# Attention output projection: the last four weight units also multiplied in plain f32, and their operand copied out once

**Profile.** The page is one execution under the profiler, slowest core; times in us unless marked ns, Lnnn a source line. Parts: engine busy times, 40 slices in busy tenths (PEclk is TensorE's granted clock), DMA queues, the critical chain, the costliest instruction groups (busy, mean ns, idle before and its releaser), DMA issues.

```text
span 972.8 us, 13280 instructions; the slowest of 8 cores (968.4 to 972.8 us)
## 1 busy us (share of the span) xinstructions
PE 955.4 (98%) x5407; PEld 919.6 (95%) x5407; DVE 569.7 (59%) x798; ACT 480.4 (49%) x686; POOL 0.9 (0%) x8
## 2 busy tenths in 40 slices
PE   8999999999999999999999999999999999999997
PEld 8999999999999999999999999999999998778785
DVE  5965454654545565562578455654332457887886
ACT  5765442454524454352454455444221334779875
POOL 0000000000000000000000000000000000000000
PEclk9999999999999999999999999999999999999999
DMA  8533333244232353351430444446332347079995
GB/s 271 184 93 131 109 102 108 66 130 130 87 108 66 109 170 112 108 173 44 132 130 1 130 151 133 150 132 202 122 130 87 108 134 227 18 231 331 325 326 191
DMA packets 37788, 138.46 MB, mean 142 GB/s; under 512 B 4704, under 2 KB 4832, under 8 KB 37216
## 3 DMA queue, kind: packets, MB, share of 16 engines
q1 hardware_dynamic: 37440, 137.06, 44.1%
q10 hardware_dynamic: 288, 0.55, 0.2%
HBM read 137.07 MB, written 0.52 MB: 141 GB/s over the span
## 4 chain that ended last, share of the span: by engine, by line
PE 83%; DMA 7%; DVE 6%; ACT 4%; issue 0%; DVEq 0%; ACTq 0%; SPq 0%
PE bank L716 26%; PE bank L718 26%; PE bank L717 26%; DMA w_raw<-in_w_units 3%; DMA w_late<-in_w_units 2%; DVE w_cut_lo L1435 1%; DVE w_cut_lo L1436 1%; ACT h_rest_hi L1182 1%; DMA y<-in_x_win 1%; PE bank L1077 1%; ACT w_cut_hi L1171 1%; PE bank L870 1%; ACT s_t L1340 0%; PE bank L741 0%; PE bank L819 0%
## 5 line engine op out<-in xcount | busy, mean ns | idle before, releaser
L1435 DVE TENSOR_TENSOR w_cut_lo<-w_raw,w_cut_hi 128x1024 fp32r<-128x1024 f32 x127 | 154.9, 1225 | 99.9 <-ACT w_cut_hi L1171 99.7
L1171 ACT ACTIVATE w_cut_hi<-w_raw 128x1024 fp32r<-128x1024 f32 x127 | 132.7, 1051 | 51.5 <-PE bank L718 41.4
L716 PE MATMUL bank<-h_win_hi,w_cut_hi 128*128 128x384 f32 x224 | 75.9, 339 | 0.0
L717 PE MATMUL bank<-h_win_lo,w_cut_hi 128*128 128x384 f32 x224 | 75.4, 337 | 0.0
L718 PE MATMUL bank<-h_win_hi,w_cut_lo 128*128 128x384 f32 x224 | 75.4, 337 | 0.0
L716 PE MATMUL bank<-aT_hi,w_cut_hi 128*128 128x384 f32 x216 | 72.9, 337 | 0.0
L717 PE MATMUL bank<-aT_lo,w_cut_hi 128*128 128x384 f32 x216 | 72.8, 337 | 0.0
L718 PE MATMUL bank<-aT_hi,w_cut_lo 128*128 128x384 f32 x216 | 72.8, 337 | 0.0
L716 PE MATMUL bank<-hT_hi,w_cut_hi 128*128 128x384 f32 x180 | 60.9, 338 | 0.4 <-DVE hT_lo L1436 0.4
L718 PE MATMUL bank<-hT_hi,w_cut_lo 128*128 128x384 f32 x180 | 60.5, 336 | 0.0
L717 PE MATMUL bank<-hT_lo,w_cut_hi 128*128 128x384 f32 x180 | 60.5, 336 | 0.0
(11 more groups left out here) (366 smaller groups left out, 2637.3 us busy)
## 6 DMA issues: line engine op xcount, KB each, us to landing
w_raw<-in_w_units SPq DMA_DIRECT2D x167, 512.0 KB, 3.9
w_late<-in_w_units SPq DMA_DIRECT2D x45, 512.0 KB, 10.6
w_raw<-in_x_units SPq DMA_DIRECT2D x32, 512.0 KB, 3.8
x_rest_in<-in_x_rest SPq DMA_DIRECT2D x2, 1280.0 KB, 16.6
y<-in_x_win SPq DMA_DIRECT2D x4, 384.0 KB, 9.8
dist<-in_dist SPq DMA_DIRECT2D x1, 1536.0 KB, 22.5
x_res<-in_x_win SPq DMA_DIRECT2D x1, 1536.0 KB, 10.4
q_scale<-in_q_scale SPq DMA_DIRECT2D x1, 512.0 KB, 10.7
```

Of the source, the lines that this page charges most:

```text
L716: pe.matmul(dst, stat[0], mov[0], start=first, stop=False)
L717: pe.matmul(dst, stat[0], mov[1], start=False, stop=False)
L1171: act.activation(unit(u, slice(None))[0], raw(u), ACT.Copy, scale=1.0 if scale is None else scale) \
L1435: return dve.tensor_tensor(dst, src, hi.bitcast(f32), ALU.subtract)
```

**Starting point.**

| | before |
|---|---|
| time, median of 3 runs | 982.41 us (981.46 to 983.24) |
| the profiled execution's own time | 974.65 us |
| its span on the slowest core | 972.8 us |
| spans of the 8 cores | 968.4 to 972.8 us |
| TensorE matmul busy | 955.4 us (98%) |
| VectorE / ScalarE busy | 569.7 us (59%) / 480.4 us (49%) |
| DMA, mean over the span | 138.46 MB, 142 GB/s |
| granted TensorE clock, by core | 0.996 to 1.0 |

**Computes.**

```python
for layer in range(2):
    h = rms_norm(x, g_pre_mix[layer])
    h = retention_mixer(h, ...) if layer == 0 else windowed_gqa_mixer(h, w_in_attn, w_out_attn, sink)
    x = x + rms_norm(h, g_post_mix[layer])
    h = squared_relu_mlp(rms_norm(x, g_pre_mlp[layer]), w_up[layer], w_down[layer])
    x = x + rms_norm(h, g_post_mlp[layer])

# the end of windowed_gqa_mixer: 16 heads of 64, so out is 1024 x 1024 and w_out 1024 x 1024, all f32
probs = jax.nn.softmax(jnp.concatenate([scores, sink_col], axis=-1), axis=-1)[..., :-1]
out = jnp.einsum('bnhgqk,bnkhd->bnqhgd', probs.astype(vb.dtype), vb)
return out.reshape(B, S, nq) @ w_out
```

**Patch.** All eight AO units are now plain. The operand `at_full` becomes the whole 1024 x 128 block in f32, and ScalarE copies each PV bank out into it once. The cuts of AO 4 to 7 on ScalarE and VectorE are gone, and so are VectorE's two subtractions that made `atT_lo`. The raw slots of AO 4 to 7 are now released by TensorE's reading instead of by the cut.

```diff
-RAW, WS, PLAIN_UNITS, AHEAD = 4, 4, 4, 5
+RAW, WS, PLAIN_UNITS, AHEAD = 4, 4, KT, 5
...
 ACT_ORDER
-    *scored(2), *turned(0), *turned(1), ("PV", 0), *scored(3), ("PV", 1), *cuts("AO", (4,)), *cuts("AO", (5,)),
-    *turned(2), *turned(3), ("PV", 2), *cuts("AO", (6,)), *cuts("AO", (7,)), *cuts("UP1", (0, 0)), ("PV", 3),
-    *cuts("UP1", (0, 1)), *cuts("UP1", (0, 2)), *both("AO", 2), *cuts("UP1", (0, 3)), *both("HT", 2)]
+    *scored(2), *turned(0), *turned(1), ("PV", 0), *scored(3), ("PV", 1), *turned(2), *turned(3), ("PV", 2),
+    *cuts("UP1", (0, 0)), ("PV", 3), *cuts("UP1", (0, 1)), *cuts("UP1", (0, 2)), *both("AO", 2),
+    *cuts("UP1", (0, 3)), *both("HT", 2)]
...
 DVE_ORDER: the same four cuts left out
...
-    at_full = sb("at_full", [P, KT // 2, P], f32, operand0)
-    atT = pair("atT", [P, KT // 2, P], operand0 + 2 * D)
+    at_full = sb("at_full", [P, KT, P], f32, operand0)
...
             def load(u):
-                if before in PLAIN:
+                if before in READ_MIDWAY and before in PLAIN:
                     sp.wait_ge(unit_read, READ_MIDWAY.index(before) + 1)
+                elif before in PLAIN:
+                    job_ended(sp, LAST_JOB[before])
                 elif before is not None:
                     await_cut(sp, before)
...
-                stream(n, lambda b: at_full[:, b, :] if b < KT // 2 else cut(atT, b - KT // 2), lambda b: None, KT, some)
+                stream(n, lambda b: at_full[:, b, :], lambda b: None, KT, some)
...
 ScalarE, attn_out
-                if g < 2:
-                    act.activation(at_full[rows, :, :], whole, ACT.Copy).then_inc(evacuated[BANK[n]], 1)
-                else:
-                    act.activation(atT[0][rows, :, :], whole, ACT.Copy).then_inc(at_hi, 1)
+                act.activation(at_full[rows, part(g // 2, GROUP), :], whole, ACT.Copy).then_inc(evacuated[BANK[n]], 1)
...
 VectorE: attn_out
-                if g < 2:
-                    return
-                dve.wait_ge(at_hi, g - 1)
-                hi, lo = (t[rows, :, :] for t in atT)
-                minus(lo, bank(n)[rows, :].rearrange("p (j t) -> p j t", j=GROUP), hi) \
-                    .then_inc(evacuated[BANK[n]], 1)
```

More of the change, by code:

```diff
@@ L336 @@
     *cuts("AQ", (1, 3)), ("QT", 0), *both("AV", 3), ("AQ", 1), *scored(0), *scored(1), ("QT", 1), ("NORM", 0),
[L337 to L340, removed]
+    *scored(2), ("NORM", 1), *turned(0), *scored(3), *turned(1), ("NORM", 2), ("NORM", 3), *turned(2), *turned(3),
+    ("PV", 2), ("PV", 3), *cuts("UP1", (0, 0)), *cuts("UP1", (0, 1)), *cuts("UP1", (0, 2)), *both("AO", 2),
+    *both("HT", 2), *cuts("UP1", (0, 3))]
 def last_turns(order):
@@ L1685, in turn_probs @@
                 bank_rest(n, lo, hi)
-            def attn_out(n, g):
-                rows = slice(HD * (g % 2), HD * (g % 2) + HD)
-                if g < 2:
-                    return
-                dve.wait_ge(at_hi, g - 1)
-                hi, lo = (t[rows, :, :] for t in atT)
-                minus(lo, bank(n)[rows, :].rearrange("p (j t) -> p j t", j=GROUP), hi) \
-                    .then_inc(evacuated[BANK[n]], 1)
             def normed(n, use, ready):
@@ L1720, in turn_x @@
             def turn_x(n, half):
-                dve.wait_ge(at_hi, 2 + half + 1)
+                dve.wait_ge(at_hi, half + 1)
                 hi, lo = (t[:, part(half, 4), :] for t in h1T)
@@ L1748, in _ @@
                    "UP": hidden, "DOWN": down, "AK": attn_keys, "XT": lambda n, half: None, "AQ": attn_queries,
-                   "QT": turn_queries, "AV": attn_values, "SC": attn_scores, "PT": turn_probs, "PV": attn_out,
+                   "QT": turn_queries, "AV": attn_values, "SC": attn_scores, "PT": turn_probs, "PV": lambda n, g: None,
                    "AO": attn_project, "HT": turn_x, "UP1": lambda n, q, half: None if q or half else residual_factor(),
```

**Estimate beforehand.** The prediction took the weight loads to pace the kernel from 870 us, DMA share 1.00 to 1.02. Nearly all of TensorE's 2.3 us saving would be given back, leaving 981.9 us, range 979.8 to 983.4.

**After the run.** About level: a run takes 0.24% more time than it did.

| | before | after |
|---|---|---|
| median | 982.45 us (9 runs) | 985.14 us (9 runs) |
| ratio | | 1.0024, 95% interval 1.0014 to 1.0034 |
| the profiled execution's own time, its span | 974.65, 972.8 us | 985.14, 983.4 us |
| granted TensorE clock, by core | 0.996 to 1.0 | 0.972 to 0.983 |

The change made the kernel slower, by 2.7 us between the medians and by 2.4 us in the ratio, whose interval runs from 1.4 to 3.3 us. In some executions of every kernel the cores of a die are granted less of the clock and take longer, and the ratio leaves out one such execution of each kernel (1084.37 and 1008.44 us). The two traces are 10.6 us apart, four times the 2.7 us, because they aren't of equal executions: that of before lies 7.8 us under its own median, at full clock. So the difference of the spans isn't the change's cost.

A forecast was written before the change was run, and what follows sets the result against it.

The forecast's parts named there:

- the size of a plain f32 matmul: AO 4 to 7 on TensorE: 0.43 us each, eight take 3.44 us against 5.71 us, so AO ends about 2.3 us earlier.
- The second term, the later release of the slots: Next four loads wait for TensorE's reading of AO 4 to 7, until about 863.3 us; the queue shouldn't run dry.
- the prediction's own way to the other side: Later slot release opens a gap in the load stream or costs queue depth: 2.5 us later, 984.9 us; slower 0.08.
- What follows is paced by the loads, so TensorE's share is given back: From 870 us DMA engines are full; TensorE starting UP1 2.3 us sooner waits 2.3 us longer for weights.
- nothing ahead of the reading of AO 3 moved: The load stream starts at 859.81 us, when AO 3 has been read; nothing ahead of that point moves.
- the cuts and subtractions taken off ScalarE and VectorE: In AO, the removed work of ScalarE and VectorE releases nothing that TensorE waited for.

**Why the prediction was wrong.**

**The step that failed: the size of a plain f32 matmul.** The prediction read four rows in 1.72 us as four matmuls of 0.43 us, and made eight plain matmuls 3.44 us, a saving of 2.3 us. In the program a unit is two matmuls, one for each half of 512 columns, and each leaves two rows; one takes 0.86 us. The eight take 6.88 us, against 5.71 us for the 24 fp32r matmuls that they replace: 1.17 us more, not 2.3 us less. The page could have told: 24 matmuls gone and 8 added should have lowered the count of 5407 by 16, and it fell by 8, to 5399. Ahead of the result the same check was open on AO 3, the last unit that was plain already, whose two matmuls stood as x4. The Trainium skill says, in "FP8 and Floating Point Precision", section TensorE Precision Notes, that true FP32 is four passes through the array. The traces here have 3.7 times as long for it: 0.86 us against 0.23 us for one fp32r matmul of the same 512 columns, so three fp32r matmuls are the cheaper form by 19%.

**The main cause of the measured outcome** is this longer block on TensorE. From the first plain matmul to the turning of the tokens it took 21.8 us in place of 20.7 us. With plain f32 put in alone, the weight slots still being released early, a die's mean span grew by 0.9 ± 0.2 us at full clock. Ten extra fp32r matmuls at the end of the kernel before's projection, 2.33 us with no plain f32 added, cost 1.6 ± 0.2 us, about the same share of their length, so it's the length that counts, and not the number format.

**The second term, the later release of the slots.** The prediction let TensorE free a unit every 0.87 us or so, faster than the 1.58 us of a load, and so found no gap. It frees one every 1.72 us. The five loads that had gone out within 3.65 us took 7.19 us in the trace of after. The later release without the longer block (three fp32r matmuls on other tensors in place of each plain one, the cuts left out; 5.83 us for the five loads) cost 0.6 ± 0.2 us. This was the prediction's own way to the other side; it put it at 2.5 us, and it's a quarter of that. Its two statements on it don't fit together: by its release times the fifth load goes out at 863.3 us, where it went out at 863.46 us before, and yet it is called 2.5 us late (and of these times 862.9 us should be 862.4 us, at 0.87 us a unit). Measured, the fifth came 3.5 us later than it had. Together with the first term it makes 1.5 us, and the whole change measured again gave +1.5 ± 0.2 us at full clock and +1.5 ± 0.5 us on a die at 0.97.

**What is left open.** The first measurement gave 2.7 us by the medians, 2.4 us by the ratio (1.4 to 3.3). The 1.5 us lie within that interval. They are of the mean span of a die at full clock; in the slowest core's time no later comparison told the kernels apart (ratio 1.0004, 0.9974 to 1.0034). The remaining 0.9 to 1.2 us may be the uncertainty of two medians, or the chip, where every execution of after had a mean clock under 0.99 on both dies; the clocks of before in those runs aren't known. This wasn't settled.

**"What follows is paced by the loads, so TensorE's share is given back": the premise held, the conclusion didn't.** The DMA share of 1.0 behind 870 us was real, and loads held back by up to 5.7 us cost 3.6 us at full clock. But some 70% of TensorE's extra time arrived too, at full clock, because the loads themselves wait for TensorE's end. Behind the projection VectorE first finishes the turned tokens and then cuts ten units of the up projection (UP1) in a row. Those cuts free the slots of the ninth load behind the reading of AO 3 and of those after it. With ten extra matmuls the tenth load went out 28.1 us after the first plain matmul where it had gone out after 25.8 us, and with the whole change after 26.9 us. The prediction took a later end of the projection to mean only less waiting for weights. A real saving would have moved these loads forward by the same way; that most of it would have arrived is an inference, as no run here made the block shorter than before by more than 0.2 us, and none moved the cuts ahead of the turned tokens.

TensorE isn't far behind as a pacer: 60 loads are 95 us, and the 64 units x 1.40 us = 90 us of matmuls, with the transposes between them. Where a core was at 0.81 from about 875 us to the end, in the trace with the loads held back, the stretch from the first matmul of UP1 to the end took 110 to 114 us against 105 and 107 us on the two cores at full clock, so there TensorE is the pacer. With the whole change the stretch took 102.4 to 103.1 us at a clock of 0.91 to 0.92 and 101.1 to 104.9 us at 0.98 to 1.00, so that much clock cost nothing there.

**Right:** nothing ahead of the reading of AO 3 moved by the change (at full clock the first plain matmul starts between 846 and 851 us with and without it), and the cuts and subtractions taken off ScalarE and VectorE released 0.2 us at most.

**A theory that fell, on the two chips where both kernels' clocks are known:** that the burst of plain f32 lowers the clock. After the burst the trace of after showed 0.81 for up to 30 us on end, where that of before had 1.00 as far as 960 us. On one chip the two kernels were granted the same: 0.9697 and 0.9701 on one die, 0.9446 and 0.9447 on the other; and on another chip core 0 went through the same burst and the 40 us behind it at 1.00, and 18 of 24 dies ran the changed kernel above 0.99, against 31 of 58 without the change.

**What to carry to other kernels.**

Ahead of taking an instruction's time from a trace, divide by the number of instructions in the program and not by the rows; a plain f32 matmul has two rows. Plain f32 costs more on TensorE than the three fp32r products that replace it (0.86 against 0.70 us at 512 columns), so what it saves must be work on the other engines that something waits for. A DMA share of 1.0 doesn't mean that the loads wait for nothing: look at what each load waits for. Here TensorE's end starts VectorE's cuts and the cuts free the slots, so a delay of TensorE arrives as a delay of the loads.

**What the runs showed of the hardware.**

The granted clock had a third level: 0.81 of 2.4 GHz, neither 1.2 nor 2.4 GHz, with TensorE busy nearly all of the time ahead of it. In the trace of after it came in stretches of 8 to 30 us, on core 0 also at 436 to 450 us and 808 to 822 us, far ahead of the changed code. In the trace with the loads held back, at full clock until then, six of eight cores were at 0.81 for the last 100 us. The Trainium skill, in "TensorE: Matmul & The Clock Gate", section Seeing it yourself, has a peak-current limiter that takes a whole die to 13/16 of its clock, 1.95 GHz. The level agrees. That it is the whole die doesn't, and here the measurement decides: the clock fell by pairs of cores. At 436 to 450 us cores 0 and 1 were at 0.81 while cores 2 and 3, of the same die, stayed at 1.00. In the 178 executions of all kernels whose clocks are known the mean clocks of cores 0 and 1, 2 and 3, 4 and 5, 6 and 7 never differed by more than 0.007, and the two pairs of a die differed by more than 0.015 in 61 of 356 cases, as in this execution of the kernel before (982.22 us): 0.995, 0.997, 0.977, 0.976 on die 0.

How often it falls depended on the chip: the kernel before took 978.0 us on one, 982.4 on another and, with both dies below 0.98, 1002.8 us on a third. That is nine times the effect looked for. With the loads held back, die 0 of the third chip was granted 0.975 where the kernel before had 0.970, and die 1 0.947 where it had 0.945: on this chip the kernel with more idle time had the higher clock. That the idle time is the reason wasn't tested.
